# Group 2 of a dilated attention: scores, exponential and mask of eight heads in one piece, GpSimd's products with the inverse one step later

## The chip, the cores and the metric

One Trainium2 chip. The kernel runs on 8 cores, one batch element each, with no exchange between them. The time is that of the slowest core, in microseconds of the device. The traces are from the slowest core. A step is named n below, as in the code's main loop.

## The reference

An encoder block on x of shape (8, 2048, 1024). After an RMS norm one projection gives queries, keys, values, the input of a convolution and gate logits. Attention has three groups of eight heads (head size 64) with dilations 1, 4 and 16; a query sees the keys that lie at most 64 places away on its own strided sequence. The three groups are mixed by their log-sum-exp, which is the same as adding up numerators and denominators over the groups and dividing once:

```python
for g, (window, dilation) in enumerate(((128, 1), (512, 4), (2048, 16))):
    o_g, lse_g = dilated_window_attention(q[:, :, g], k[:, :, g], v[:, :, g],
                                          dilation, window // (2 * dilation))
mix = softmax(stack(lses), axis=0)
attn = sum(mix[..., None] * stack(outs), axis=0)
...
x = x + (g_a * y_a + g_b * y_b) @ w_out
h2 = rmsnorm(x, norm2_w)
gt, up = split(h2 @ w_ffn_in)
x = x + (silu(gt) * up) @ w_ffn_out
```

Here y_a is the attention's output after a projection, y_b that of a depthwise convolution of width 31 with a layer norm, and g_a and g_b are sigmoids of the gate logits.

## The kernel before

The kernel is written engine by engine: each engine has one list of instructions, in the order in which the code issues them, and semaphores connect them. The stages are the first norm with the convolution's input (to about 92 us), the attention's main loop (to about 487 us), the gates mixed with the convolution, the merge and the output projection, and the feed-forward network.

The main loop has one entry per 128 queries: 17 each in groups 0 and 1, and 16 in group 2, 50 in all (NE is 50). Entry e goes through the loop in several steps n, each engine doing its part of several entries in every step. In a step TensorE projects the keys of entry n (L307), then computes the scores of entry m = n-2 for the heads of half 1, projects the values of entry n-1, computes the scores of half 0, projects the queries of entry n+1, transposes the queries of entry n (L414) and the keys of entry n-1 (L423), and multiplies the weights of entry m with the values (L342, `weigh`). A projection is eight matmuls of 128x512. In the last steps the projections that have run out are replaced by gate matmuls (L354).

ScalarE, in step n, computes the inverse root of the queries' mean square (L636 and L638, `rms`), squares the keys (L675), exponentiates the scores of half 1 (L648, `expo`), does the keys' inverse root, exponentiates half 0, copies the values (L694) and squares the queries of entry n+1 (L701). In group 2 it then computes the inverse of the denominators of entry n-4 (L660, L661, L663, `inverse`). VectorE evacuates the transposes (L900, L905), sums squares (L880), adds up the products of entry n-3 (L873), scales queries and keys by their inverse roots (L887) and masks the exponentials (L1077, `mask`). GpSimd rotates queries and keys (L1113, L1114, L1116, `rope`, called the turn here) and, in groups 0 and 1, masks half 1. In group 2 it has no mask; it multiplies the numerators with the inverse (L1132, L1134, `finish`, called the products here) between the turn of the queries and that of the keys:

```python
for n in range(0, NE + 2):
    ...
    rope(n, qn[n % 2], n, 0, "rope_q")
    ...
    if 0 <= n - 4 < NE - 2 and ENT[n - 4][0] == 2:
        finish(ENT[n - 4][1])
    ...
    rope(i, kn[i % 2], NE + i, 2, "rope_k")
```

The inverse lies in one buffer (`rds[0]`) for the entries t = 0 to 14 of group 2. So `inverse` of entry t waits until the products of entry t-1 have read it:

```python
if 1 <= t < 15:
    e.wait_ge(sem("at_fin"), 2 * t)
```

In the last step, n = 51, GpSimd issues the loads of four blocks of gate weights (L1123) ahead of the products; TensorE needs the first of them for the gate matmuls that follow the loop.

## Time and profile before

| | us |
|---|---|
| median of 3 runs | 1215.09 |
| lowest and highest run | 1214.59, 1218.6 |
| time of the profiled execution | 1219.18 |
| span of its slowest core (core 3) | 1217.7 |
| spans of all cores | 1205.3 to 1217.7 |
| TensorE busy in the span of core 3 | 1143.2 |
| ScalarE, VectorE, GpSimd busy | 430.1, 637.2, 355.7 |

The profiled execution's own time is 1.5 us above the span of its slowest core. Busy time is a sum over stages that differ, so it doesn't tell what sets the time of one stage. In the timeline, every row has the start and the duration in us, the engine, the line, what is written and read, and in brackets the idle time ahead of it and what ended that. In the rows by stretch, the first figure is the length of the stretch, then come the busy times of TensorE, its weight load, VectorE, ScalarE and GpSimd with their instructions, the granted clock of TensorE (1.00 is full), and the DMA engines' share and rate.

### The profile page before, as it was taken

To read this page: it belongs to the slowest core of one execution; us is meant where nothing else is said; L and a number is where in the kernel's file an instruction comes from. 1 tells how busy PE (TensorE), PEld (TensorE's weight loads), DVE (VectorE), ACT (ScalarE), POOL (GpSimd) and SP (SyncE) were. 2 spreads that over 40 slices of the span, in tenths; PEclk is the share of its full clock that TensorE was granted. 3 is DMA by queue.
4 is the path that set the end of the run, shared out by engine and by line. 5 is a ranking of instruction groups with operands and counts; after the bars stand their busy time and mean duration, and the time that the engine had idled before them with its cause. 6 is when DMAs were issued, how large, how long until landed. Compare 5 with 4: busy or idle time off the path is not lost.

```text
span 1217.7 us, 19886 instructions; the slowest of 8 cores (1205.3 to 1217.7 us)
## 1 busy us (share of the span) xinstructions
PE 1143.2 (94%) x6352; PEld 556.6 (46%) x6352; DVE 637.2 (52%) x886; ACT 430.1 (35%) x758; POOL 355.7 (29%) x499
## 2 busy tenths in 40 slices
PE   4998999999999887898989997999999999999998
PEld 1344554455565554453434442444444444444443
DVE  5445777788888776369516664321242221432234
ACT  3635666566646665455521222211001111001100
POOL 1005766666654655334015341000000000000000
PEclk9899999999999999899989999999999999999999
DMA  9923220500020000502662239332201322100025
GB/s 202 227 49 51 38 49 2 105 2 1 2 45 2 1 1 1 81 10 44 108 126 61 78 85 210 56 58 53 52 1 22 57 52 44 18 1 1 1 78 199
DMA packets 39539, 69.16 MB, mean 57 GB/s; under 512 B 19984, under 2 KB 20624, under 8 KB 37136
## 3 DMA queue, kind: packets, MB, share of 16 engines
q0 software_dynamic: 11808, 38.34, 18.6%
q1 hardware_dynamic: 27632, 29.56, 8.6%
q8 instruction: 55, 0.90, 0.3%
q14 instruction: 44, 0.36, 0.1%
HBM read 93.64 MB, written 8.39 MB: 84 GB/s over the span
## 4 chain that ended last, share of the span: by engine, by line
PE 77%; DMA 6%; DVE 5%; POOL 3%; issue 3%; ACT 3%; SPq 3%; ACTq 0%; POOLq 0%; DVEq 0%
PE ps_all L307 17%; PE ps_all L580 12%; PE ps_all L564 12%; PE ps_all L558 12%; DMA arena<-xb 4%; PE ps_all L354 3%; PE ps_all L342 3%; PE ps_all L531 3%; SPq L252 2%; PE ps_all L503 2%; PE ps_all L497 2%; PE ps_all L327 1%; PE ps_all L295 1%; PE ps_all L414 1%; PE ps_all L309 1%
## 5 line engine op out<-in xcount | busy, mean ns | idle before, releaser
L307 PE MATMUL ps_all<-arena 128*128 128x512 bf16 x1112 | 267.6, 385 | 2.6 <-DVE arena L887 2.6
L1046 DVE TENSOR_TENSOR arena<-ps_all,arena 128x512 bf16<-128x512 f32 x88 | 60.8, 691 | 235.6 <-PE ps_all L564 235.6
L767 ACT ACTIVATE arena<-ps_all 128x512 f32<-128x512 f32 x88 | 52.5, 597 | 356.8 <-PE ps_all L558 356.7
L307 PEld LDWEIGHTS ps_all<-arena 128*128 128x128 bf16 x1112 | 123.0, 120 | 101.7 <-issue 17.0
L558 PE MATMUL ps_all<-arena 128*128 128x512 bf16 x704 | 166.3, 379 | 0.3 <-issue 0.3
L564 PE MATMUL ps_all<-arena 128*128 128x512 bf16 x704 | 166.3, 379 | 0.0
L580 PE MATMUL ps_all<-arena 128*128 128x512 bf16 x704 | 152.4, 379 | 0.0
L354 PE MATMUL ps_all<-arena 128*128 128x512 bf16 x480 | 108.2, 389 | 8.2 <-ACT arena L724 5.0
L1068 DVE TENSOR_TENSOR arena<-ps_all,arena 128x512 f32<-128x512 f32 x96 | 66.4, 691 | 85.7 <-PE ps_all L580 85.7
L558 PEld LDWEIGHTS ps_all<-arena 128*128 128x128 bf16 x704 | 68.9, 98 | 83.5 <-issue 0.8
L580 PEld LDWEIGHTS ps_all<-arena 128*128 128x128 bf16 x704 | 68.9, 98 | 83.1
L564 PEld LDWEIGHTS ps_all<-arena 128*128 128x128 bf16 x704 | 68.9, 98 | 83.0
L1222 POOL DMA_DIRECT2D arena<-w_fi x22 | 11.7, 532 | 292.8 <-PE ps_all L564 264.1
L648 ACT ACTIVATE arena<-ps_all 128x1024 bf16<-128x1024 f32 (+1 forms) x96 | 84.4, 879 | 20.8 <-PE ps_all L323 10.6
L1113 POOL TENSOR_TENSOR arena<-arena 128x128 f32<-128x128 bf16 x98 | 55.9, 571 | 93.0 <-DVE arena L887 89.8
L887 DVE TENSOR_TENSOR arena<-ps_all,arena 128x512 bf16<-128x512 f32 x98 | 67.7, 691 | 23.2 <-ACT arena L638 22.9
L354 PEld LDWEIGHTS ps_all<-arena 128*128 128x128 bf16 x480 | 47.7, 100 | 68.0 <-issue 14.4
L880 DVE TENSOR_REDUCE arena<-arena 128x8 f32<-128x512 bf16 x98 | 66.6, 679 | 17.5 <-ACT arena L675 16.2
L1077 DVE TENSOR_TENSOR arena<-arena,cm_sb 128x1024 bf16<-128x1024 bf16 (+1 forms) x64 | 56.2, 878 | 23.4 <-ACT arena L648 23.4
L1077 POOL TENSOR_TENSOR arena<-arena,cm_sb 128x1024 bf16<-128x1024 bf16 x32 | 68.1, 2127 | 0.0
L531 PE MATMUL ps_all<-arena 128*128 128x512 bf16 x256 | 59.5, 379 | 4.5 <-DVE arena L1021 4.4
L724 ACT ACTIVATE arena<-ps_all,vecs_sb 128x512 bf16<-128x512 f32 x64 | 43.1, 688 | 58.2 <-PE ps_all L354 48.7
(139 smaller groups left out, 1358.6 us busy)
## 6 DMA issues: line engine op xcount, KB each, us to landing
arena<-w_fi POOLq DMA_DIRECT2D x22, 512.0 KB, 5.1
arena<-w_a POOLq DMA_DIRECT2D x9, 1024.0 KB, 11.0
arena<-xb SPq DMA_DIRECT2D x32, 256.0 KB, 4.5
outT<-arena SPq DMA_DIRECT2D x32, 256.0 KB, 2.3
arena<-xb SPq DMA_DIRECT2D x3, 2048.0 KB, 13.5
arena<-w_fo POOLq DMA_DIRECT2D x22, 256.0 KB, 6.0
arena<-arena SPq DMA_DIRECT2D x128, 32.0 KB
arena<-w_g POOLq DMA_DIRECT2D x15, 256.0 KB, 4.4
```

The source lines that it names most:

```text
L307: mm = e.matmul(psb[bank], lhsT=hT[:, kc, toks], rhs=w[:, kc, :], start=(kc == 0), stop=(kc == 7))
L354: mm = e.matmul(psb[GBANK[k]], lhsT=gw_of[i][:, kc, :], rhs=hT[:, kc, tok(tb)], start=(kc == 0), stop=(kc == 7))
L531: mm = e.matmul(psb[4 + u % 2], lhsT=wo[:, c, kc, :], rhs=z[tb % 2][:, kc, :], start=(kc == 0), stop=(kc == 7))
L558: mm = e.matmul(psb[2 * (nf % 2)], lhsT=fiw[f % 6][:, 0, kc, :], rhs=h2[tb][:, kc, :], start=(kc == 0), stop=(kc == 7))
L564: mm = e.matmul(psb[2 * (nf % 2) + 1], lhsT=fiw[f % 6][:, 1, kc, :], rhs=h2[tb][:, kc, :], start=(kc == 0), stop=(kc == 7))
L580: mm = e.matmul(psb[4 + nd % 4], lhsT=fo[:, c * 128:(c + 1) * 128], rhs=aT[tb][:, fi, :], start=(fi == 0), stop=(fi == len(grp) - 1))
L648: e.activation(out=pv[:, :, :, 0:nq], in_=st[:, :, :, 0:nq], func=AF.Exp, scale=0.125).then_inc(sem("at_exp"), 1)
L880: e.tensor_reduce(out=ss[i % 2], in_=sq.rearrange("p (h c) -> p h c", h=8), axis=AX.X, op=ALU.add).then_inc(sem(rdsem), 1)
L887: e.tensor_tensor(out=out[i % 2].rearrange("p (h c) -> p h c", h=8), in0=psb[bank].rearrange("p (h c) -> p h c", h=8), in1=rb, op=ALU.mult ...
L1046: e.tensor_tensor(out=aT[tb][:, fi, :], in0=psb[2 * (nf % 2) + 1], in1=sgf[nf % 2], op=ALU.mult).then_inc(sem("ffn_a"), 1)
L1068: e.tensor_tensor(out=x1[tb][:, c, :], in0=psb[4 + nd % 4], in1=x1[tb][:, c, :], op=ALU.add).then_inc(sem("ffn_acc"), 1)
L1077: return e.tensor_tensor(out=pv, in0=pv, in1=mb, op=ALU.mult)
```

## The change

Groups 0 and 1 stay as they are. In group 2 the eight score matmuls (128 columns each) are issued in one place, where half 1 stood, into the same two PSUM banks; ScalarE reads both banks in one ACTIVATE of 1024 elements a partition, and VectorE masks all 1024 in one instruction. `at_st` and `at_exp` then rise by 2 at once. GpSimd's products with the inverse are issued one step later than before; the inverse itself stays where it is, and so does its wait for `at_fin`. The products of entry 13, which the loop no longer reaches, are issued behind the loop.

```diff
+    ptj = [bv(B_P, 4096).rearrange("p (s x c) -> p s x c", s=2, x=2)[:, :, i, 0:512] for i in range(2)]
...
+        def scores2(m):
+            i = KI[m]
+            s0 = (m % 8) * 128
+            for pr in range(4):
+                for hh in range(2):
+                    rows = slice(64 * hh, 64 * hh + 64)
+                    mm = e.matmul(psb[4 + hh][:, pr * 128:pr * 128 + 128], lhsT=kT[i % 2][rows, pr, :], rhs=qT[rows, pr, s0:s0 + 128],
+                                  start=True, stop=True)
+            mm.then_inc(sem("at_st"), 2)
...
-                scores(m, 1)
+                if g == 2:
+                    scores2(m)
+                else:
+                    scores(m, 1)
...
-            if am and HASK[m]:
+            if am and HASK[m] and ENT[m][0] < 2:
                 e.wait_ge(sem("at_exp"), 2 * KI[m] + 1)
                 scores(m, 0)
...
-                    e.wait_ge(sem("mask_d"), ENT[m][1] + 1)
+                    e.wait_ge(sem("mask_a"), KI[m + 1])
...
+        def expo2(m):
+            i = KI[m]
+            e.wait_ge(sem("at_st"), 2 * i + 2)
+            e.wait_ge(sem("at_a"), m)
+            e.wait_ge(sem("at_b"), m)
+            e.activation(out=ptj[i % 2].rearrange("p s (h c) -> p h s c", h=2),
+                         in_=ps_all[:, 4 * 512:6 * 512].rearrange("p (h s c) -> p h s c", h=2, s=2),
+                         func=AF.Exp, scale=0.125).then_inc(sem("at_exp"), 2)
...
             if 0 <= m < NE and ENT[m][0] == 2:
-                mask(e, m, 1).then_inc(sem("mask_d"), 1)
+                e.wait_ge(sem("at_exp"), 2 * KI[m] + 2)
+                pv = ptj[KI[m] % 2].rearrange("p s (h c) -> p s h c", h=4)
+                mb = mask_of(m).rearrange("p (o u n) -> p o u n", o=1, u=1).broadcast_to([128, 2, 4, 128])
+                e.tensor_tensor(out=pv, in0=pv, in1=mb, op=ALU.mult).then_inc(sem("mask_a"), 1)
...
-            if 0 <= m < NE and HASK[m]:
+            if 0 <= m < NE and HASK[m] and ENT[m][0] < 2:
                 mask(e, m, 0).then_inc(sem("mask_a"), 1)
...
-            if 0 <= n - 4 < NE - 2 and ENT[n - 4][0] == 2:
+            if 0 <= n - 5 < NE - 2 and ENT[n - 5][0] == 2:
                 e.wait_ge(sem("rope_q"), min(n + 1, NE))
-                finish(ENT[n - 4][1])
+                finish(ENT[n - 5][1])
...
+        finish(13)
```

The order of the instructions shows the same in three places. First ScalarE, in one step of the middle of group 2, from the inverse root of the queries to the next inverse. Each row has the line, the operation, what it writes and reads, and the semaphores for which it waits. Before:

```order
L636 ACTIVATE arena<-arena,cf_sb 128x8 [waits s_red_q,s_sc_q]
L638 ACTIVATE arena<-arena 128x8 [waits s_ln_q]
L675 ACTIVATE arena<-ps_all 128x512 [waits s_k_mm,s_red_k]
L648 ACTIVATE arena<-ps_all 128x512 [waits s_at_st,s_at_b]
L636 ACTIVATE arena<-arena,cf_sb 128x8 [waits s_red_k,s_sc_k]
L638 ACTIVATE arena<-arena 128x8 [waits s_ln_k]
L648 ACTIVATE arena<-ps_all 128x512 [waits s_at_st,s_at_a]
L694 ACTIVATE arena<-ps_all 128x4x2x64 [waits s_v_mm,s_at_b,s_at_a]
L701 ACTIVATE arena<-ps_all 128x512 [waits s_q_mm,s_red_q]
L660 ACTIVATE arena<-arena 64x512 [waits s_acc_a,s_acc_b,s_at_fin]
```

And now; the lines have moved, L649 and L651 are the inverse roots, L697 and L725 the squares, L668 the exponential, L718 the copy of the values, and L682 is the first instruction of the inverse:

```order
L649 ACTIVATE arena<-arena,cf_sb 128x8 [waits s_red_q,s_sc_q]
L651 ACTIVATE arena<-arena 128x8 [waits s_ln_q]
L697 ACTIVATE arena<-ps_all 128x512 [waits s_k_mm,s_red_k]
L668 ACTIVATE arena<-ps_all 128x2x2x256 [waits s_at_st,s_at_a,s_at_b]
L649 ACTIVATE arena<-arena,cf_sb 128x8 [waits s_red_k,s_sc_k]
L651 ACTIVATE arena<-arena 128x8 [waits s_ln_k]
L718 ACTIVATE arena<-ps_all 128x4x2x64 [waits s_v_mm,s_at_b,s_at_a]
L725 ACTIVATE arena<-ps_all 128x512 [waits s_q_mm,s_red_q]
L682 ACTIVATE arena<-arena 64x512 [waits s_acc_a,s_acc_b,s_at_fin]
```

One exponential stands where the first of two stood, ahead of the keys' inverse root, and the inverse still waits for `at_fin`, which the products raise.

Next VectorE in such a step, from the adding up of half 1 (L873) over the scaling of the queries (L887) to that of the keys and the last mask (L1077). Before:

```order
L873 TENSOR_TENSOR arena<-ps_all,arena 128x512 [waits s_at_b,s_acc_b,s_at_fin]
L887 TENSOR_TENSOR arena<-ps_all,arena 128x512 [waits s_ln_qr,s_t_q]
L880 TENSOR_REDUCE arena<-arena 128x8 [waits s_sq_k,s_ln_k]
L1077 TENSOR_TENSOR arena<-arena,cm_sb 128x512 [waits s_at_exp]
L873 TENSOR_TENSOR arena<-ps_all,arena 128x512 [waits s_at_a,s_acc_a,s_at_fin]
L887 TENSOR_TENSOR arena<-ps_all,arena 128x512 [waits s_ln_kr,s_t_k]
L1077 TENSOR_TENSOR arena<-arena,cm_sb 128x512 [waits s_at_exp]
```

And now, with L897 the adding up, L911 the scaling, L904 the sum of squares and L942 the mask:

```order
L897 TENSOR_TENSOR arena<-ps_all,arena 128x512 [waits s_at_b,s_acc_b,s_at_fin]
L911 TENSOR_TENSOR arena<-ps_all,arena 128x512 [waits s_ln_qr,s_t_q]
L904 TENSOR_REDUCE arena<-arena 128x8 [waits s_sq_k,s_ln_k]
L942 TENSOR_TENSOR arena<-arena,cm_sb 128x2x512 [waits s_at_exp]
L897 TENSOR_TENSOR arena<-ps_all,arena 128x512 [waits s_at_a,s_acc_a,s_at_fin]
L911 TENSOR_TENSOR arena<-ps_all,arena 128x512 [waits s_ln_kr,s_t_k]
```

The second mask is gone, and the first covers both halves.

Last GpSimd at the end of the loop, from the turn of the last keys on. Before (L1132 and L1134 are the products, L1123 the loads of gate weights):

```order
L1113 TENSOR_TENSOR arena<-arena 128x128 [waits s_at_fin,s_sc_k,s_rope_k]
L1114 TENSOR_TENSOR arena<-arena 128x128
L1116 TENSOR_TENSOR arena<-arena 128x8x16 [waits s_rope_km]
L1132 TENSOR_TENSOR arena<-arena 64x4x128 [waits s_rope_q,s_fin_rd]
L1134 TENSOR_TENSOR arena<-arena 64x4x128 [waits s_at_fin]
L1123 DMA arena<-w_g 128x1024 [waits s_at_fin,s_v_mm]
L1123 DMA arena<-w_g 128x1024 [waits s_v_mm] x3
L1132 TENSOR_TENSOR arena<-arena 64x4x128 [waits s_rope_q,s_fin_rd]
L1134 TENSOR_TENSOR arena<-arena 64x4x128 [waits s_at_fin]
```

And now (L1159 and L1161 are the products, L1150 the loads):

```order
L1140 TENSOR_TENSOR arena<-arena 128x128 [waits s_at_fin,s_sc_k,s_rope_k]
L1141 TENSOR_TENSOR arena<-arena 128x128
L1143 TENSOR_TENSOR arena<-arena 128x8x16 [waits s_rope_km]
L1159 TENSOR_TENSOR arena<-arena 64x4x128 [waits s_rope_q,s_fin_rd]
L1161 TENSOR_TENSOR arena<-arena 64x4x128 [waits s_at_fin]
L1150 DMA arena<-w_g 128x1024 [waits s_at_fin,s_v_mm]
L1150 DMA arena<-w_g 128x1024 [waits s_v_mm] x3
L1159 TENSOR_TENSOR arena<-arena 64x4x128 [waits s_rope_q,s_fin_rd]
L1161 TENSOR_TENSOR arena<-arena 64x4x128 [waits s_at_fin]
L1159 TENSOR_TENSOR arena<-arena 64x4x128 [waits s_at_fin,s_fin_rd]
L1161 TENSOR_TENSOR arena<-arena 64x4x128 [waits s_at_fin]
```

The rows look the same, but each pair of products belongs to the entry before the one that it belonged to, and so waits for an inverse of the step before; one more pair stands at the end.

## Rows read from the trace of the kernel before

**Rows 1.** The page, part 1: busy time, share of the span, instructions of each engine
```profile
PE 1143.2 (94%) x6352; PEld 556.6 (46%) x6352; DVE 637.2 (52%) x886; ACT 430.1 (35%) x758; POOL 355.7 (29%) x499
```

**Rows 2.** Busy time of each engine by step (14 stretches asked, 371 to 490 us)
```profile
371.02:377.85 6.83, 6.83 (x51) 4.41 (x49) 5.91 (x11) 3.78 (x10) 1.71 (x4) 1.00 0.00 0
377.85:387.52 9.67, 7.19 (x51) 4.39 (x49) 7.17 (x11) 7.34 (x16) 5.87 (x9) 1.00 0.01 2
...
404.50:412.03 7.53, 7.53 (x50) 4.47 (x49) 5.56 (x10) 3.77 (x9) 4.16 (x8) 0.91 0.01 2
...
472.59:481.77 9.18, 7.56 (x47) 3.67 (x46) 3.55 (x7) 3.57 (x6) 2.88 (x5) 0.91 0.00 0
```

**Rows 3.** The waits from 371 to 478 us: total, times, longest
```profile
POOL arena L1132 <- ACT arena L663: 29.6, 11, 4.9
...
PE ps_all L414 <- POOL arena L1116: 14.4, 6, 2.5
PEld ps_all L323 <- issue: 9.9, 26, 0.4
```

**Rows 4.** Timeline of the first stalled step: start, duration, engine, line
```profile
380.17 1.28 POOL L1132 TENSOR_TENSOR arena<-arena 64x512 bf16<-64x512 f32 x1 [4.42 <-ACT arena L663]
...
381.59 1.27 POOL L1134 TENSOR_TENSOR arena<-arena 64x512 bf16<-64x512 f32 x1
...
383.13 0.43 POOL L1113 TENSOR_TENSOR arena<-arena 128x128 f32<-128x128 bf16 x1 [0.26 <-POOL arena L1134]
...
384.08 0.45 POOL L1116 TENSOR_TENSOR arena<-arena 128x128 bf16<-128x128 f32 x1
...
385.63 0.45 POOL L1116 TENSOR_TENSOR arena<-arena 128x128 bf16<-128x128 f32 x1
...
386.44 0.38 PE L414 MATMUL ps_all<-cm_sb,arena 128*128 128x128 bf16 x4 [2.48 <-POOL arena L1116]
```

**Rows 5.** Timeline at 373 us: the scaling and the turn behind it
```profile
373.18 0.69 DVE L887 TENSOR_TENSOR arena<-ps_all,arena 128x512 bf16<-128x512 f32 x1
...
374.07 0.43 POOL L1113 TENSOR_TENSOR arena<-arena 128x128 f32<-128x128 bf16 x1 [2.87 <-DVE arena L887]
```

**Rows 6.** Timeline at 412 us: ScalarE from the inverse to the scaling
```profile
412.07 0.63 ACT L660 ACTIVATE arena<-arena 64x512 f32<-64x512 f32 x1
...
413.45 0.63 ACT L663 ACTIVATE arena<-arena 128x512 f32<-128x512 f32 x1
...
413.98 0.28 ACT L636 ACTIVATE arena<-arena,cf_sb 128x8 f32<-128x8 f32 x1
...
414.22 1.27 POOL L1132 TENSOR_TENSOR arena<-arena 64x512 bf16<-64x512 f32 x1 [4.86 <-ACT arena L663]
...
414.74 0.69 DVE L887 TENSOR_TENSOR arena<-ps_all,arena 128x512 bf16<-128x512 f32 x1 [0.53 <-ACT arena L638]
```

**Rows 7.** Timeline at 258 us: VectorE's 1024-wide mask beside GpSimd
```profile
258.42 2.13 POOL L1077 TENSOR_TENSOR arena<-arena,cm_sb 128x1024 bf16<-128x1024 bf16 x1
...
260.11 0.98 DVE L1077 TENSOR_TENSOR arena<-arena,cm_sb 128x1024 bf16<-128x1024 bf16 x1 [0.56 <-ACT arena L648]
...
260.50 0.88 POOL L1113 TENSOR_TENSOR arena<-arena 128x128 f32<-128x128 bf16 x1
```

**Rows 8.** TensorE's timeline at the end of the attention
```profile
478.98 1.89 PE L354 MATMUL ps_all<-arena,gx_sb 128*128 128x512 bf16 x8 [1.39 <-ACT arena L694]
...
486.66 0.38 PE L342 MATMUL ps_all<-arena 128*128 128x128 bf16 x4 [0.77 <-DVE arena L1077]
490.29 10.08 PE L354 MATMUL ps_all<-arena 128*128 128x512 bf16 x36 [3.24 <-DMA arena<-w_g]
```

**Rows 9.** Timeline of all engines over the same place
```profile
484.28 2.18 POOL L1123 DMA_DIRECT2D arena<-w_g  x4 [0.60 <-POOL arena L1134]
...
489.38 4.20 POOL L1134 TENSOR_TENSOR arena<-arena 64x512 bf16<-64x512 f32 x1
...
490.29 23.03 PE L354 MATMUL ps_all<-arena 128*128 128x512 bf16 x96 [3.24 <-DMA arena<-w_g]
```

More of the change, by code:

```diff
@@ L321, in scores @@
                     s0 = (m % 8) * 128
-                    if g == 2 or m % 8 == 7:
+                    if m % 8 == 7:
                         mm = e.matmul(out[:, 0:128], lhsT=kT[i % 2][rows, pr, :], rhs=qT[rows, pr, s0:s0 + 128], start=True, stop=True)
-                        if g < 2:
-                            mm = e.matmul(out[:, 128:256], lhsT=kT[i % 2][rows, pr, :], rhs=qT[rows, pr, 0:128], start=True, stop=True)
+                        mm = e.matmul(out[:, 128:256], lhsT=kT[i % 2][rows, pr, :], rhs=qT[rows, pr, 0:128], start=True, stop=True)
                     else:
@@ L675, in scalar @@
                 e.activation(out=sq_k, in_=psb[1], func=AF.Square).then_inc(sem("sq_k"), 1)
-            if am:
+            if am and ENT[m][0] == 2:
+                expo2(m)
+            elif am:
                 expo(m, 1)
@@ L679, in scalar @@
                 rms(n, KI[n], "ln_k", "red_k", "sc_k", ss_k, rs_k)
-            if am:
+            if am and ENT[m][0] < 2:
                 expo(m, 0)
```

## The prediction

> **What bounds the kernel now.** The page comes first: TensorE is busy for 1143.2 of 1217.7 us, so what can be won is idle time of TensorE, or time in which it runs slower [rows 1]. Next the attention's last part, cut at the start of each step on TensorE. A step without a stall takes 6.83 us, with TensorE busy for all of it [rows 2]. From the step at 377.85 us on, every second step is a long one, up to the one that ends at 472.59 us. These are 11 steps, n = 39 to 49, and together they take 472.59 - 377.85 = 94.74 us, or 8.61 each. At 6.83 they would take 75.1, so 19.6 us are lost there. The list of waits names the cause: TensorE's transposes of the queries (L414) wait 14.4 us in 6 stalls for the turn on GpSimd (L1116), and GpSimd's products (L1132) wait 29.6 us for the inverse on ScalarE [rows 3]. The rest is the clock and the start after a stall: the step at 404.50 us has no stall and takes 7.53 us at a granted clock of 0.91, 0.70 more than one at 1.00 [rows 2].
>
> The timeline of the first stalled step shows the chain. The products run from 380.17 to 382.86 us, the turn of the keys starts at 383.13, that of the queries ends at 386.08, and TensorE goes on at 386.44 [rows 4]. GpSimd is only late because its products wait for an inverse that ScalarE computes at the end of the same step, so that both turns are queued behind them.
>
> **The products one step later.** GpSimd no longer waits for the inverse of the step that it is in, and the 14.4 us go. But the inverse has one buffer. Inverse t waits for the products t-1, and these now run in the same step as inverse t, behind the turn of that step's queries. That turn waits for the scaling on VectorE, the scaling for the inverse root on ScalarE, and this is queued behind inverse t-1. So there is a new loop, once round per step:
>
> - from the start of inverse t-1 to the start of the inverse root: 412.07 to 413.98, 1.91 us [rows 6];
> - from there to the start of the scaling: 413.98 to 414.74, 0.76 [rows 6];
> - from the start of the scaling to that of the turn: 373.18 to 374.07, 0.89 [rows 5];
> - the turn, three instructions: 383.13 to 384.53, 1.40 with nothing beside it [rows 4];
> - from the turn to the products: no row shows this hand-over; that from the products to the turn is 382.86 to 383.13, so 0.27 [rows 4];
> - the products: 380.17 to 382.86, 2.69 [rows 4];
> - from the products back to ScalarE: the other way, from the inverse's end (413.45 + 0.63 = 414.08) to the products (414.22), takes 0.14, so 0.15 [rows 6].
>
> That is 8.07 us. Now the mask: VectorE gets to it just behind the scaling and the sum of squares, when GpSimd is in the turn. In groups 0 and 1, where the mask already has 1024 elements, the first instruction of a turn beside it takes 0.88 us [rows 7] against 0.43 without it [rows 4]. I add these 0.45 and get 8.52, say 8.5 us a step. The range for the step is from 8.07, if the mask misses the turn, to 8.97, if two instructions are hit.
>
> The Trainium skill ("SBUF — State Buffer", Who interferes with whom) says that a VectorE instruction with two inputs in SBUF and a GpSimd instruction that reads SBUF exclude each other, and that the later one stands still until the first is through. By that rule a mask that has got in holds the turn for its own remaining length; the mask in the row runs from 260.55, when GpSimd's own mask ends, to 261.09, so 0.54 us and a step of 8.6 instead of 8.5. The trace agrees in kind: the instruction that was held took 0.88.
>
> **What TensorE does in it.** Its own step is 6.83 us. The weight load waits 0.38 us ahead of each of the two places with scores (9.9 us in 26 times) [rows 3], and one place is left. Most of this lies under matmuls still running, so between 0 and 0.38 a step is saved; I take 0.1, for a step of 6.7, near the lower end because TensorE shows as busy throughout. TensorE then has 1.8 us to spare in a step of 8.5. The inverse of entry 0 has no one to wait for, so the loop begins with n = 40: n = 39 takes 6.7, the 10 steps n = 40 to 49 take 85, in all 91.7 against 94.74. That wins 3.0 us. The steps n = 36 to 38 win 0.1 each, 0.3.
>
> **Exponential and mask.** Costed at nothing for the rest: one ACTIVATE and one mask of double width in place of two save a fixed part each, on engines that have 1 us or more to spare in a step of 8.5 (VectorE is busy for 7.2 and ScalarE for 7.3 even in the long steps, with two masks of which one is held by GpSimd [rows 2]). If that cover went, they would cost what they exceed 8.5 by. The keys' inverse root is queued behind the whole exponential now, and the scaling of the keys behind the whole mask; the turn of the keys waits for that, but it is the last thing that GpSimd does in a step, and TensorE wants its result only late in the next.
>
> **The end of the loop.** Here GpSimd issued the four loads of gate weights at 484.28, behind products that had waited for ScalarE, 11.7 us after the step that began at 472.59 [rows 9]. TensorE was done at 487.04 [rows 8] and stood until the first block had landed, at 490.29: 3.25 us. Afterwards the products ahead of the loads belong to inverse 11 and not 12. In the loop's terms the products of entry 10 end 1.5 us after the start of step 50 (the last turn ends 1.44 ahead of it, by 386.08 to 387.52 [rows 2, 4], and 2.96 later the products are through); inverse 11 follows 0.15 later, its products 2.15 after its start and for 2.7, and the loads 0.6 behind them: 7.1 us after the start of the step, 4.6 earlier than before. That covers the 3.25. Step 50 also loses the wait of 1.39 us for the copy of the values, which stood behind the second exponential [rows 8]; of this I count 1.15, the rest staying as a hand-over. So the gates start 4.4 us earlier against the start of step 50. What comes behind must not be late: TensorE needs the sigmoid behind the products of entry 13 for its tenth gate, five gates of 1.73 us after the restart, so at 472.59 + 13.3 + 8.65 = 494.5 us on the old scale. These products, drawn out to 4.20 us beside VectorE's long instruction, end at 493.58 [rows 9], and a sigmoid comes on top; but the last inverse moves up with the single exponential, by about the 1.2 counted above. It holds by about 1 us.
>
> Behind the old stall 36 matmuls took 10.08 us [rows 8]; the other 60 of the 96 took 23.03 - 10.08 = 12.95, or 0.216 each [rows 9]. So the first 36 lost 10.08 - 7.77 = 2.3 us to the clock. With the stall shorter I take half, 1.15, and keep 0 and 2.3.
>
> **The sum.** 3.0 + 0.3 + 4.4 + 1.15 = 8.9 us. On the profiled execution's own time, 1219.18, that is 1210.3. This execution is 4.1 us above the median of the runs shown; taking the same 8.9 from the median gives 1215.1 - 8.9 = 1206.2, rounded to 1206. What follows the loop is a chain of gates, convolution and layer norm that starts from TensorE, so it moves along with it.
>
> **The rivals.**
>
> *The loop doesn't bind.* If the products got through ahead of ScalarE's need, the steps would go at TensorE's 6.7 us: 11 x (8.61 - 6.7) = 21.0, with 5.9 from the rest 26.9, so 1188. Against it stands the sum above, all but two hand-overs from rows; for it only that 8.07 would have to be wrong by 1.4. Chance 0.09.
>
> *GpSimd's part of the loop grows.* The mask could hold the turn twice, and the products too, as VectorE's long instruction did at 489.38 (4.20 instead of 1.27). With 9.2 us a step the loop costs 92 + 6.7 = 98.7, 4.0 more than before, and the end wins 5.9: 1213, no change that can be measured. Chance 0.14.
>
> *Slower, by the clock.* Before, TensorE stands once in two steps, and every other of these stalls draws a slow step, 0.70 us. Afterwards it stands in every step. A slow step of 0.70 more hides in the 1.8 to spare. It decides from 1.8 + 0.9 = 2.7 us more a step on, when the gain of 8.9 is eaten up as well. With two thirds of each step's work at 1.2 GHz instead of 2.4, the step is 6.7 x 1.67 = 11.2, so 10 x 2.7 = 27 more: 1233. For it speaks that the drops come behind stalls; against it that a stall of 1.8 is shorter than 2.4 and that only every other of these had a drop. The Trainium skill ("TensorE: Matmul & The Clock Gate", HAM oscillation — how this bites in real kernels) describes a loop with a wait in every turn that finds the clock low again each time; this is that case, and the trace so far shows it in half of the stalls. Chance 0.07.
>
> **How the numbers follow.** The forecast, a loop of 8.07 to 8.97 us on ScalarE, VectorE and GpSimd, has 0.70. Its own range is 1201 (8.07: 4.5 more) to 1211 (8.97: 4.5 less); with the clock's 1.15 either way 1200 to 1212. For 8 in 10 I add the rival with no change and the half between here and the fast one: 1197 to 1214. A measurement of this kernel tells a change of 0.3%, 3.6 us, from none. Faster by more: most of the 0.70 and the 0.09, 0.77. Within it: 0.14. Slower: 0.07 and a little for what I don't see, 0.09.
>
> **What would show it.** In the profile after: the wait of L414 for GpSimd shrinks to some tenths, and in its place the queries' projection waits for the scaling on VectorE, about 1.2 us in each step, and ScalarE's inverse for the products (L1161) in every step. The steps are all alike, near 8.5 us, instead of 6.8 and 9.6 in turn. The wait of TensorE for the gate weights is gone. Steps of 6.7 us without a wait on ScalarE would prove me wrong, as would a granted clock under 0.8 in these steps.

## The result, and the profile after

The changed kernel is faster: the ratio of its time to that of the kernel before is 0.9911, with a 95% interval of 0.9895 to 0.9927. On the median of 1215.1 us that is 10.8 us, where 8.9 were forecast, and 1204.3 us against a forecast of 1206. Its profiled execution took 1205.7 us, with a span of 1204.2 us on its slowest core (core 2), against 1219.18 and 1217.7 before.

Taken over all six runs its median is 1217.15 us, above the forecast's upper end of 1214, because three of the six ran with a die at a lower clock, for which the forecast had no term, as did half of the runs of the kernel before beside them (median over six 1232.8), and the ratio leaves all these out.

TensorE's steps in group 2 answer to [rows 2]; the columns are the same. The steps shown are n = 39, 40, 41 and 49, from the transposes of the queries of one step to those of the next, and last the stretch from the start of step 50 to the gates:

```profile
378.39:384.96 6.57, 6.57 (x49) 4.45 (x48) 5.54 (x9) 5.43 (x11) 2.87 (x7) 1.00 0.00 1
384.96:393.29 8.33, 7.07 (x50) 4.35 (x49) 6.05 (x10) 5.46 (x12) 5.45 (x9) 1.00 0.01 4
393.29:401.52 8.23, 7.07 (x49) 4.36 (x49) 6.04 (x10) 5.42 (x12) 5.35 (x9) 1.00 0.00 0
...
459.15:467.38 8.23, 7.02 (x49) 3.97 (x50) 6.06 (x10) 5.40 (x11) 5.35 (x9) 1.00 0.00 0
468.53:482.45 13.92, 9.49 (x72) 4.88 (x69) 7.21 (x10) 7.87 (x12) 10.05 (x12) 1.00 0.43 69
```

From n = 36 to n = 39 a step takes 6.57 us, and TensorE is busy for all of it. From n = 40 on all steps are alike: one of 8.33 and nine of 8.23 or 8.24 us. Nothing is left of the long and short steps in turn. The granted clock is 1.00 in each of them, where the step at 404.50 us before had 0.91.

The waits from 385 to 468 us, as in [rows 3] with total, times and longest:

```profile
ACT arena L682 <- POOL arena L1161: 20.3, 10, 2.1
POOL arena L1140 <- DVE arena L911: 19.8, 10, 2.0
...
PE ps_all L308 <- DVE arena L911: 8.7, 9, 1.1
...
PE ps_all L427 <- issue: 1.8, 10, 0.2
```

L682 is the inverse on ScalarE, L1161 the second of the two products, L1140 the first instruction of a turn, L911 the scaling, L308 a projection and L427 the transposes of the queries. TensorE waits 8.7 us for the scaling in nine places and 1.8 us at the transposes, instead of 14.4 us for the turn in six. And ScalarE's inverse, which waited for no products before, now waits for them in each of ten steps, 2.0 us each time.

One round of the loop, in the timeline of the step at 420 us, answers to [rows 4 to 6]:

```profile
420.61 0.63 ACT L682 ACTIVATE arena<-arena 64x512 f32<-64x512 f32 x1 [2.05 <-POOL arena L1161]
...
422.52 0.28 ACT L649 ACTIVATE arena<-arena,cf_sb 128x8 f32<-128x8 f32 x1
...
423.28 0.69 DVE L911 TENSOR_TENSOR arena<-ps_all,arena 128x512 bf16<-128x512 f32 x1 [1.62 <-ACT arena L651]
...
424.18 0.43 POOL L1140 TENSOR_TENSOR arena<-arena 128x128 f32<-128x128 bf16 x1 [1.97 <-DVE arena L911]
...
424.65 0.89 DVE L942 TENSOR_TENSOR arena<-arena,cm_sb 128x1024 bf16<-128x1024 bf16 x1
...
425.14 0.72 POOL L1143 TENSOR_TENSOR arena<-arena 128x128 bf16<-128x128 f32 x1
...
426.07 1.27 POOL L1159 TENSOR_TENSOR arena<-arena 64x512 bf16<-64x512 f32 x1 [0.20 <-POOL arena L1143]
...
427.48 1.28 POOL L1161 TENSOR_TENSOR arena<-arena 64x512 bf16<-64x512 f32 x1
...
428.85 0.63 ACT L682 ACTIVATE arena<-arena 64x512 f32<-64x512 f32 x1 [2.06 <-POOL arena L1161]
```

From the inverse at 420.61 to the next at 428.85 are 8.24 us, the length of the step. The parts: 1.91 to the inverse root, 0.76 to the scaling, 0.90 to the turn, 1.68 for the turn, 0.21 to the products, 2.69 for these, and 0.09 back to the inverse.

The end of the loop answers to [rows 8, 9]. First all engines:

```profile
475.69 2.18 POOL L1150 DMA_DIRECT2D arena<-w_g  x4 [0.60 <-POOL arena L1161]
...
479.34 1.26 POOL L1161 TENSOR_TENSOR arena<-arena 64x512 bf16<-64x512 f32 x1
479.92 1.23 DVE L942 TENSOR_TENSOR arena<-arena,cm_sb 128x1024 bf16<-128x1024 bf16 x1 [2.74 <-ACT arena L668]
...
481.51 0.38 PE L352 MATMUL ps_all<-arena 128*128 128x128 bf16 x4 [2.93 <-DVE arena L942]
```

The loads of gate weights (L1150) go out at 475.69, 7.2 us after the start of step 50, against 11.7 before. TensorE no longer waits for them. It is held by something else instead: the wide mask of the last entry (L942) starts while the second of the products is running and takes 1.23 us, and the last `weigh` (L352) waits 2.93 us for it. Of these 2.93 us, 1.02 are the wide exponential ahead of the mask and 1.23 the mask. Then the gates on TensorE:

```profile
482.45 17.81 PE L364 MATMUL ps_all<-arena 128*128 128x512 bf16 x74
```

They begin 13.92 us after the start of step 50, against 17.70 before. The first 96 of them take 22.56 us, against 23.03 before [rows 9].

### The profile page after: what moved, and what is told of

It reads as the page before. It is cut to its first block, busy times and chain, and to the rows that moved or that the text cites. A ratio compares the mean times of both kernels' runs of the same rounds, so it can differ in the third digit from the quotient of the medians.

```text
span 1204.2 us, 19805 instructions; the slowest of 8 cores (1193.6 to 1204.2 us)
## 1 busy us (share of the span) xinstructions
PE 1134.8 (94%) x6352; PEld 553.0 (46%) x6352; DVE 633.6 (53%) x870; ACT 428.1 (36%) x742; POOL 354.6 (29%) x499
## 4 chain that ended last, share of the span: by engine, by line
PE 80%; POOL 6%; DMA 5%; ACT 4%; issue 3%; DVE 3%; ACTq 0%; POOLq 0%; DVEq 0%; SPq 0%
PE ps_all L308 15%; PE ps_all L593 13%; PE ps_all L577 13%; PE ps_all L571 12%; PE ps_all L364 8%; DMA arena<-xb 4%; PE ps_all L544 3%; PE ps_all L352 3%; PE ps_all L510 2%; PE ps_all L516 2%; POOL arena L1161 2%; POOL arena L1159 2%; PE ps_all L327 1%; PE ps_all L296 1%; PE ps_all L310 1%
## 5 line engine op out<-in xcount | busy, mean ns | idle before, releaser
L308 PE MATMUL ps_all<-arena 128*128 128x512 bf16 x1112 | 265.1, 383 | 11.3 <-DVE arena L911 11.3
L308 PEld LDWEIGHTS ps_all<-arena 128*128 128x128 bf16 x1112 | 123.0, 120 | 112.2 <-issue 27.7
L1250 POOL DMA_DIRECT2D arena<-w_fi x22 | 11.7, 533 | 292.0 <-PE ps_all L577 262.7
L1140 POOL TENSOR_TENSOR arena<-arena 128x128 f32<-128x128 bf16 x98 | 55.3, 564 | 116.2 <-DVE arena L911 113.3
L911 DVE TENSOR_TENSOR arena<-ps_all,arena 128x512 bf16<-128x512 f32 x98 | 67.6, 689 | 36.4 <-ACT arena L651 36.4
L904 DVE TENSOR_REDUCE arena<-arena 128x8 f32<-128x512 bf16 x98 | 66.5, 679 | 14.5 <-ACT arena L697 13.3
L661 ACT ACTIVATE arena<-ps_all 128x1024 bf16<-128x1024 f32 x64 | 65.3, 1021 | 9.4 <-PE ps_all L327 8.0
L1245 POOL TENSOR_TENSOR arena<-arena 128x512 bf16<-128x512 f32 x32 | 40.5, 1267 | 49.3 <-DVE arena L1031 49.2
```

Source lines behind the costliest of these rows:

```text
L308: mm = e.matmul(psb[bank], lhsT=hT[:, kc, toks], rhs=w[:, kc, :], start=(kc == 0), stop=(kc == 7))
L661: e.activation(out=pv[:, :, :, 0:nq], in_=st[:, :, :, 0:nq], func=AF.Exp, scale=0.125).then_inc(sem("at_exp"), 1)
L904: e.tensor_reduce(out=ss[i % 2], in_=sq.rearrange("p (h c) -> p h c", h=8), axis=AX.X, op=ALU.add).then_inc(sem(rdsem), 1)
L911: e.tensor_tensor(out=out[i % 2].rearrange("p (h c) -> p h c", h=8), in0=psb[bank].rearrange("p (h c) -> p h c", h=8), in1=rb, op=ALU.mult ...
```

## The experiments

Ten more kernels were run. The ratio is always to the kernel before, run beside them on the same chip. The length of a step is read in the timeline between two transposes of queries, for n = 40 to 49.

| kernel | ratio (95%) | steps n = 40 to 49, us |
|---|---|---|
| changed | 0.9911 (0.9895 to 0.9927) | 8.33, then 8.23 to 8.24 |
| changed, two inverse buffers | 0.9804 (0.9790 to 0.9819) | 6.61 to 7.04, mean 6.80 |
| products one step later alone | 0.9915 (0.9900 to 0.9930) | 8.14 to 8.29 |
| pieces in one alone | 0.9977 (0.9967 to 0.9988) | 6.75 to 9.32 in turn |
| before, two inverse buffers | 1.0012 (0.9999 to 1.0025) | 6.95 to 9.63 in turn |
| changed, mask last | 0.9909 (0.9892 to 0.9925) | 8.07, then 8.22 to 8.24 |
| before, loads early | 0.9970 (0.9957 to 0.9983) | 6.96 to 9.44 in turn |
| changed, products first | 0.9839 (0.9825 to 0.9853) | 6.72 to 7.98, mean 7.36 |
| changed, shared scratch | 0.9931 (0.9918 to 0.9945) | 8.41, 8.31, 8.76, then 8.28 to 8.30 |
| two buffers and later products, two pieces | 0.9853 (0.9839 to 0.9866) | 6.78 to 7.72, mean 7.20 |
| changed, mask of 8 elements | 0.9881 (0.9863 to 0.9899) | 7.78, then 7.95 to 7.98 |

### A second buffer for the inverse

The room (2 KB a partition) comes from letting the turns of queries and keys share their scratch, and from the spare end of the arena.

```diff
-            rd = rds[1 if t == 15 else 0]
+            rd = rds[1 if t == 15 else 2 * (t % 2)]
...
-            if 1 <= t < 15:
-                e.wait_ge(sem("at_fin"), 2 * t)
+            if 2 <= t < 15:
+                e.wait_ge(sem("at_fin"), 2 * (t - 1))
```

> The changed kernel with a second buffer for the inverse: entries of even and odd number in group 2 write different ones, and inverse t waits for the products t-2. The room comes from letting the two turns share their scratch, which costs a wait of GpSimd for itself. The output stays the same. Theory (the single buffer closes a loop ScalarE, VectorE, GpSimd of 8.24 us): the ten steps n = 40 to 49 fall from 8.24 to 6.6 to 6.9 us, ScalarE's inverse no longer waits for the products, and the ratio to the kernel before goes from 0.991 to 0.979 to 0.982. Rival (GpSimd or VectorE is simply full, or the clock sets the step): the steps stay above 7.8 us and the ratio at 0.989 to 0.992.

The ratio is 0.9804, inside what the theory gave and outside what the rival gave. The ten steps, 6.61 to 7.04 us, reach a little beyond the 6.6 to 6.9 expected. The two longest waits of ScalarE and TensorE's weight load that are left in the same stretch (L728 is the square of the queries, L339 the scores):

```profile
ACT arena L728 <- PE ps_all L311: 7.4, 10, 0.9
...
PEld ps_all L339 <- issue: 4.2, 11, 0.4
```

The wait of the inverse for the products is gone, and so is TensorE's wait for the scaling. Two steps of this kernel, with the columns of [rows 2]:

```profile
412.78:419.80 7.02, 7.02 (x50) 4.54 (x49) 6.05 (x10) 5.96 (x13) 5.64 (x9) 1.00 0.00 1
420.63:427.43 6.80, 6.80 (x49) 4.42 (x49) 5.88 (x10) 5.45 (x11) 5.60 (x9) 1.00 0.01 4
```

TensorE is busy from end to end: 7.02 of 7.02 and 6.80 of 6.80. It sets the step again, as far as busy time shows; the mean of 6.80 is still 0.23 us over the 6.57 of n = 36 to 39, and that rest was not taken apart. This is the fastest kernel of the study, at 1193.9 us in the median of its runs.

Because the buffer came with shared scratch, that was run alone as a control, with one inverse buffer:

```diff
+                if KI[n] >= 1:
+                    e.wait_ge(sem("rope_k"), KI[n])
                 rope(n, qn[n % 2], n, 0, "rope_q")
...
-                rope(i, kn[i % 2], NE + i, 2, "rope_k")
+                e.wait_ge(sem("rope_q"), n + 1)
+                rope(i, kn[i % 2], NE + i, 0, "rope_k")
```

> Control for the second buffer: the changed kernel with the scratch shared by the two turns and GpSimd's waits for itself, but one inverse buffer. Theory: the extra waits lie where GpSimd is idle, the steps stay at 8.24 and the ratio at 0.990 to 0.992. Rival (the gain of the second buffer came from the other order of waits): ratio under 0.988.

It came out at 0.9931, a little worse than expected, with steps of mostly 8.3 us. The ten steps together are 1.1 us longer than in the changed kernel, out of some 2.4 us by the ratio; where the rest lies isn't shown. So the gain doesn't come from the sharing. Between this control and the kernel with two buffers lie 0.9931 - 0.9804 = 1.3% or 15.4 us, and the ten steps, which together went from 83.5 to 68.0 us, are all of it.

And the second buffer without the later products, with the same edit on the kernel before:

> The kernel before with the second buffer for the inverse and the scratch shared by the two turns, the products where they were. Theory: before the change the buffer holds nobody, the turns are queued behind products that wait for the inverse of the same step; the pattern of 6.8 and 9.6 us stays, ratio 0.998 to 1.003. Rival (the second buffer alone is worth as much as with the later products): ratio under 0.99.

The ratio is 1.0012, no change. The waits from 385 to 465 us are the old ones, GpSimd's products (L1135) for the inverse and the transposes (L417) for the turn:

```profile
POOL arena L1135 <- ACT arena L666: 20.8, 9, 5.3
...
PE ps_all L417 <- POOL arena L1119: 12.8, 6, 2.7
```

So the buffer, with the shared scratch that it needs, brings nothing while the products wait for the inverse of their own step. Once they don't, it brings 15 us against the control with the same scratch, and 13 us (0.9911 - 0.9804) against the changed kernel.

### One part of the change at a time

The products one step later, the rest as before:

```diff
-            if 0 <= n - 4 < NE - 2 and ENT[n - 4][0] == 2:
+            if 0 <= n - 5 < NE - 2 and ENT[n - 5][0] == 2:
...
-                finish(ENT[n - 4][1])
+                finish(ENT[n - 5][1])
...
+        finish(13)
```

> The kernel before with the products of GpSimd one step later and nothing else. Theory: the loop comes with the later products alone; the steps are all alike at 8.1 to 8.3 us, a little under or at those of the changed kernel, because the two narrow masks hold the turn for less than the wide one. The loads of the gate weights come early too. Ratio to the kernel before 0.992 to 0.995. Rival (the pieces in one bring the gain): steps of 6.8 and 9.6 us in turn stay and the ratio is above 0.998.

With 0.9915, just under the 0.992 expected, it does what the whole change does. The loop is there too: the turn (L1113) waits for the scaling (L887), and the inverse (L660) for the products (L1134), ten times:

```profile
POOL arena L1113 <- DVE arena L887: 18.2, 9, 2.3
...
ACT arena L660 <- POOL arena L1134: 16.0, 10, 1.9
```

Scores, exponential and mask in one piece, the products where they were:

```diff
-            if 0 <= n - 5 < NE - 2 and ENT[n - 5][0] == 2:
+            if 0 <= n - 4 < NE - 2 and ENT[n - 4][0] == 2:
...
-                finish(ENT[n - 5][1])
+                finish(ENT[n - 4][1])
...
-        finish(13)
```

> The changed kernel with the products back in the step where they were before: scores, exponential and mask in one piece are the only change. Theory: steps of 6.6 and 9.3 to 9.6 us in turn, TensorE again waits about 2.4 us for the turn in every second step, the stall for the gate weights is back; ratio 0.996 to 0.999. Rival (the pieces in one bring the gain): ratio 0.993 or less.

The ratio is 0.9977, 2.8 us, with the waits of the kernel before:

```profile
POOL arena L1159 <- ACT arena L685: 25.1, 10, 5.0
...
PE ps_all L427 <- POOL arena L1143: 12.3, 5, 2.7
```

The steps n = 36 to 38 take 6.57 us instead of 6.83, and behind them long and short steps take turns as before.

What the pieces in one are worth once the loop is open was asked with the two edits above on the kernel before (later products, second buffer), scores, exponential and mask in halves:

> The kernel before with the products one step later and the second inverse buffer, but scores, exponential and mask in two halves as before. It asks what the pieces in one are worth once the loop is open and TensorE sets the step. Theory (TensorE's own step of 6.57 against 6.83 us counts then): steps of 6.8 to 7.1 us, ratio to the kernel before 0.982 to 0.986, some 3 us over the kernel with one piece and two buffers (0.980). Rival (the halves are as good, since ScalarE and VectorE have time): ratio 0.981 or less.

The ratio is 0.9853 against 0.9804 with the pieces in one. That is 6 us by the ratios, but the two were measured beside different runs of the kernel before; their own medians, 1198.59 and 1193.92, are 4.7 us apart. About 3 were expected, and steps of 6.8 to 7.1. The ten steps take 7.20 us on the mean against 6.80, which makes 4.0, and the four ahead of them 6.83 against 6.57, which makes 1.0. The end gives some of this back: the first 96 gate matmuls take 20.88 us here and 22.25 in the kernel with the pieces in one. So in the steps not only the work that TensorE saves (0.26 us a step) counts. The turn (L1116) waits for the scaling (L890), 9.9 us in ten times, and the square of the queries (L704) for the projection:

```profile
POOL arena L1116 <- DVE arena L890: 9.9, 10, 1.6
...
ACT arena L704 <- PE ps_all L310: 6.3, 10, 0.8
```

Why the halves delay the scaling more was not taken apart further.

### The mask beside GpSimd

First the mask moved behind the scaling of the keys:

```diff
-            if 0 <= m < NE and ENT[m][0] == 2:
-                e.wait_ge(sem("at_exp"), 2 * KI[m] + 2)
...
             if 0 <= m < NE and HASK[m] and ENT[m][0] < 2:
                 mask(e, m, 0).then_inc(sem("mask_a"), 1)
+            if 0 <= m < NE and ENT[m][0] == 2:
+                e.wait_ge(sem("at_exp"), 2 * KI[m] + 2)
```

> The changed kernel with VectorE's wide mask moved behind the scaling of the keys, so that it no longer lies beside the turn of the queries. In the changed kernel's trace the third instruction of that turn takes 0.72 us beside the mask against 0.46. Theory (the mask's hold on GpSimd is a term of the loop): the turn falls to 1.41 us and the steps from 8.24 to 7.97, ratio to the kernel before 0.988 to 0.990; but if the mask holds the products in its new place, the step stays at 8.2 and the turn alone shows the term. Rival (the hold costs nothing, the loop is set otherwise): the turn gets shorter, nothing holds the products, and the step stays at 8.24.

The step stays at 8.22 to 8.24 us and the ratio at 0.9909. The timeline says why (L948 is the mask in its new place, L1159 and L1161 the products, L685 and L682 the inverse):

```profile
423.25 0.46 POOL L1143 TENSOR_TENSOR arena<-arena 128x128 bf16<-128x128 f32 x1
...
423.92 1.26 POOL L1159 TENSOR_TENSOR arena<-arena 64x512 bf16<-64x512 f32 x1 [0.20 <-POOL arena L1143]
...
424.19 1.53 DVE L948 TENSOR_TENSOR arena<-arena,cm_sb 128x1024 bf16<-128x1024 bf16 x1
...
425.32 1.54 POOL L1161 TENSOR_TENSOR arena<-arena 64x512 bf16<-64x512 f32 x1
...
426.95 0.63 ACT L682 ACTIVATE arena<-arena 64x512 f32<-64x512 f32 x1 [2.06 <-POOL arena L1161]
```

The turn's third instruction is down to 0.46 us, but the second of the products takes 1.54 instead of 1.27. The mask now waits for the first of the products, takes 1.53 us for that, and then holds the second. The 0.27 us have moved from the turn to the products, which stand in the same loop. This run alone doesn't tell the theory from the rival, so a second one took the hold away. It masks 8 of 1024 elements, so group 2's weights are not masked:

```diff
-                e.tensor_tensor(out=pv, in0=pv, in1=mb, op=ALU.mult).then_inc(sem("mask_a"), 1)
+                e.tensor_tensor(out=pv[:, 0:1, 0:1, 0:8], in0=pv[:, 0:1, 0:1, 0:8], in1=mb[:, 0:1, 0:1, 0:8], op=ALU.mult).then_inc(sem("mask_a"), 1)
```

> The changed kernel in which group 2's mask is applied to 8 of 1024 elements only, so the banded weights of group 2 are not masked and the output differs. It measures the mask's hold on GpSimd by itself. Theory (the hold is a term of the loop): the third instruction of the turn falls from 0.72 to 0.46 us, the products stay at 1.27 each, and the steps fall from 8.24 to 7.97 us; ratio 0.987 to 0.990. Rival (the step is set otherwise): 8.24 stays.

```profile
407.05 0.36 DVE L942 TENSOR_TENSOR arena<-arena,cm_sb 128x8 bf16<-128x8 bf16 x1
...
407.52 0.46 POOL L1143 TENSOR_TENSOR arena<-arena 128x128 bf16<-128x128 f32 x1
...
408.19 1.26 POOL L1159 TENSOR_TENSOR arena<-arena 64x512 bf16<-64x512 f32 x1 [0.20 <-POOL arena L1143]
...
409.59 1.27 POOL L1161 TENSOR_TENSOR arena<-arena 64x512 bf16<-64x512 f32 x1
...
410.96 0.63 ACT L682 ACTIVATE arena<-arena 64x512 f32<-64x512 f32 x1 [1.78 <-POOL arena L1161]
```

The turn's third instruction takes 0.46 us, the products 1.26 and 1.27, and the steps are 7.95 to 7.98 us. The ratio is 0.9881, inside the 0.987 to 0.990 expected. So the hold is a term of the loop, and it is worth 8.23 - 7.96 = 0.27 us a round.

### The products ahead of the turn

Here the inverse has its single buffer, and the loop is opened by order alone:

```diff
+            if 0 <= n - 5 < NE - 2 and ENT[n - 5][0] == 2:
+                e.wait_ge(sem("rope_q"), min(n, NE))
+                finish(ENT[n - 5][1])
             if 0 <= n < NE:
                 e.wait_ge(sem("sc_q"), n + 1)
                 rope(n, qn[n % 2], n, 0, "rope_q")
...
-            if 0 <= n - 5 < NE - 2 and ENT[n - 5][0] == 2:
-                e.wait_ge(sem("rope_q"), min(n + 1, NE))
-                finish(ENT[n - 5][1])
```

> The changed kernel with one buffer, but GpSimd's products ahead of the turn of the queries instead of behind it. Theory (the loop closes through the turn): inverse, products and back are now 2.15 + 2.69 + 0.1 = 4.9 us, so ScalarE's inverse waits for no products any more, though the buffer is single; the turn is pushed back instead in those steps in which the products run late, steps of 6.7 and 7.8 us in turn, 7.2 on the mean, ratio 0.982 to 0.985. Rival (the single buffer as such costs the time): steps stay at 8.0 or more, ratio 0.990 or more.

The ratio is 0.9839, as expected, and 8.7 us better than the changed kernel without a byte more of memory. The steps are 7.36 us on the mean, where 7.2 were expected. The timeline shows the inverse (L682) at 430.15 us, 2.4 us after the products ahead of it ended at 427.77; it waits for them no more. What is left in this step is a stall of 0.66 us at the transposes, which wait for a turn that the products have pushed back:

```profile
423.48 0.47 POOL L1143 TENSOR_TENSOR arena<-arena 128x128 bf16<-128x128 f32 x1
...
424.31 0.64 ACT L685 ACTIVATE arena<-arena 128x512 f32<-128x512 f32 x1
...
425.09 1.27 POOL L1159 TENSOR_TENSOR arena<-arena 64x512 bf16<-64x512 f32 x1 [1.14 <-ACT arena L685]
...
426.50 1.27 POOL L1161 TENSOR_TENSOR arena<-arena 64x512 bf16<-64x512 f32 x1
...
428.04 0.57 POOL L1140 TENSOR_TENSOR arena<-arena 128x128 f32<-128x128 bf16 x1 [0.27 <-POOL arena L1161]
...
430.04 0.38 PE L427 MATMUL ps_all<-cm_sb,arena 128*128 128x128 bf16 x4 [0.66 <-POOL arena L1143]
...
430.15 0.63 ACT L682 ACTIVATE arena<-arena 64x512 f32<-64x512 f32 x1
```

So it is not the single buffer as such that costs the time, but the single buffer with its reader queued behind the turn.

### The end of the loop

```diff
-            if n == NE + 1:
+            if n == NE:
                 for i in range(1, 5):
                     load_g(i)
```

> The kernel before with nothing but the four loads of gate weights issued one step earlier, ahead of the products of entry 12. It measures the term of the loop's end by itself. Theory: the stall of 3.25 us ahead of the gates goes, a part of the 2.3 us that the clock cost behind it comes back, the steps of 6.8 and 9.6 us stay; the gain is 3.3 to 5.5 us, ratio 0.9955 to 0.9973. Rival (what is won there is lost again at the gates, since the sigmoids wait for the products of entry 13): ratio above 0.999.

The ratio is 0.9970, or 3.6 us, with 2.1 to 5.2 us in the interval. TensorE's timeline, first the stall in the loop, which is still there, then the last `weigh` and the gates:

```profile
475.08 0.47 PE L414 MATMUL ps_all<-cm_sb,arena 128*128 128x128 bf16 x4 [2.29 <-POOL arena L1116]
...
490.91 0.38 PE L342 MATMUL ps_all<-arena 128*128 128x128 bf16 x4 [0.78 <-DVE arena L1077]
491.14 9.22 PE L354 MATMUL ps_all<-arena 128*128 128x512 bf16 x42
```

The gates follow at once where 3.24 us were lost before, and the first 42 of them take 9.22 us, which is 42 x 0.216 and the end of the last. The first 96 take 20.88 us instead of 23.03, so what the clock had cost behind that stall, 2.15 us, came back whole. From the start of step 50 the gates begin 14.51 us later (476.63 to 491.14) instead of 17.70. By the trace that makes 3.2 and 2.15, so 5.3 us, just beyond the interval.

## What failed in the prediction, and what held

**The step that failed** is the size of one term of the sum, the mask's hold on the turn. It was put at 0.45 us a round and measured 0.27. With two hand-overs that were 0.06 too long each, it made the round 8.52 us instead of 8.24, and so the stretch n = 39 to 49 was forecast to win 3.0 us where it won 5.5. The loop itself, as a mechanism, was forecast rightly. Three smaller terms were off too, two of them the other way, as told below, so that the total of 8.9 against 10.8 us is nearer than its parts.

**The stall that goes.** As forecast: the waits of TensorE for the turn, 14.4 us, are gone, and the runs with one part of the change each show that the later products did it.

**The loop that comes.** As forecast in its parts, its order and its place. It begins with n = 40, and the one round in the timeline has the seven parts of the sum. The second buffer opens it and wins what it held.

**The size of the loop** was 8.24 us instead of 8.52. Of the 0.28, the mask's hold makes 0.18: 0.45 was taken from a turn that began beside a mask, and 0.27 was measured. The hand-over from the turn to the products makes 0.06 (0.21 instead of 0.27), and that back to ScalarE another 0.06 (0.09 instead of 0.15); these two were the ones that no row showed. From the transposes of n = 38 to those of n = 49 the kernel before took 470.93 - 376.96 = 93.97 us and the changed one 467.38 - 378.39 = 88.99. That is a gain of 5.0. At the borders that the forecast used, the starts of the steps, the kernel before took the 94.74 us from 377.85 to 472.59, and the changed one 6.70 us for n = 39 and 82.54 for the ten steps, 379.29 to 468.53, in all 89.24. The forecast had 6.7 and 85. So the gain there is 5.5 us where 3.0 had been put in.

The hold was taken too large because it depends on how the two instructions lie against each other. In the row from which 0.45 came, the turn starts at 260.50 and the mask ends at 261.09, so 0.59 us of the mask are left [rows 7]. In the changed kernel the mask starts at 424.65 us, while the turn's second instruction is running, and ends at 425.54; the third begins at 425.14, 0.15 us after the second has ended. So 0.40 us of the mask are left, and the hold is 0.26. Both holds are what is left of the mask less 0.14. In the kernel with two buffers, in six of the ten rounds the mask starts just ahead of the turn's second instruction. Its timeline (L945 is the mask, L1143, L1144 and L1146 the turn):

```profile
425.14 0.43 POOL L1143 TENSOR_TENSOR arena<-arena 128x128 f32<-128x128 bf16 x1 [0.24 <-POOL arena L1146]
425.49 0.69 DVE L945 TENSOR_TENSOR arena<-arena,cm_sb 128x1024 bf16<-128x1024 bf16 x1
425.53 0.94 POOL L1144 TENSOR_TENSOR arena<-arena 128x128 f32<-128x128 bf16 x1
...
426.61 0.46 POOL L1146 TENSOR_TENSOR arena<-arena 128x128 bf16<-128x128 f32 x1
```

There 0.65 us of the mask are left, and the instruction takes 0.94 instead of 0.43, a hold of 0.51, again 0.14 less. In these six rounds the hold is 0.44 to 0.53; in the other four the mask starts just behind the second instruction, and the third is held by 0.26, as in the changed kernel. The rule of the Trainium skill that was weighed ("SBUF — State Buffer", Who interferes with whom) has the later instruction wait until the first is through. The trace agrees in kind, with those 0.14 us less in every place. For the loop the run with the mask of 8 elements decides for 0.27.

**TensorE's own step** was off as well: 6.57 us, not 6.7. One place with scores less is worth 0.26 us, not 0.1. In the four steps n = 36 to 39, in which nothing else binds, that makes 1.0 us where 0.4 had been put in.

**The end of the loop.** The loads came early and the stall went, as forecast. But the gates start 13.92 us after step 50 and not 13.3. The wide mask of the last entry falls beside the second of the products and takes 1.23 us instead of 0.69, and the last `weigh` needs it whole. The difference of 0.54 is near the 0.6 us by which the gates are late, though no run takes it away by itself. So the term was 3.8 us, not 4.4.

**The clock.** The first 96 gate matmuls took 22.56 us at a mean granted clock of 0.93, where the kernel with the loads alone early took 20.88. So 1.7 us are still lost, and 0.5 came back instead of 1.15. Before, they took 23.03, so 2.15 us were lost; the forecast's 2.3 had counted the end of the last matmul in. In two runs nothing was lost there, 20.88 us each (loads early, and two buffers and later products in two pieces), in the changed kernel and in those with two buffers, with the later products alone, with shared scratch and with the products first it was 0.9 to 1.7; what decides that isn't shown. In the steps themselves the granted clock stayed at 1.00, so the slow rival did not come: stalls of 1.0 us in every step didn't lower it, where it had fallen behind three of six stalls of about 2.4. The loop that the Trainium skill describes in the place cited for this rival waits longer in each turn than this one did, so it was not that case.

The parts add up: from the transposes of n = 35 (356.46 and 358.68) to the start of step 50 (472.59 and 468.53) 116.13 - 109.85 = 6.3 us, of which 5.5 lie in n = 39 to 49 and 0.8 in n = 36 to 38. With 3.8 and 0.5 from the end that makes 10.6, near the 10.8 of the ratio.

**The rivals.** That the loop doesn't bind was refuted by ten waits of the inverse of 2.0 us each. That it grows to 9.2 was refuted by the step of 8.23. The price of the first, 26.9 us, is near what the second buffer brings (23.8 us against the kernel before).

**Exponential and mask in one piece** had been costed at nothing but 0.1 us a step. They are worth nothing under the loop: 0.9915 without them against 0.9911 with them. Alone they bring 2.8 us, and with the loop open 5 to 6 us.

## What to carry to other kernels

Work moved one step later takes its reader's place in the queue with it. Before moving it, go round every buffer that the moved work reads and ask what now stands between the last read and the next write. If that way leads through other engines and back, its sum is a lower bound of the new step. Here it could be added up from rows before anything was run, to within 0.3 us. A second buffer, or the reader put ahead of the work that closes the circle, opens it.

An edit that measures as nothing has not been shown useless: the second buffer gave a ratio of 1.001 alone and 1.1% behind the other edit, and the pieces in one gave 0.0% under the loop and 0.4 to 0.5% without it. Test it again after each change of what binds.

## What the runs showed of the hardware

How long VectorE's mask holds a GpSimd instruction depends on how they lie. It takes 0.69 us for 1024 elements with nothing beside it. In the rounds of the changed kernel, of the kernel with two buffers, of that with the mask last and of that with the later products alone, and in groups 0 and 1 of the kernel before, a GpSimd instruction that started while a mask was running took longer by the part of the mask that was left at its start, less 0.12 to 0.15 us: 0.45 with 0.59 left, 0.51 with 0.65, 0.27 with 0.40, 0.19 with 0.33 (a mask of 512 elements), and 0.01 with 0.15. A mask of 1024 elements that started while a GpSimd instruction ran ended some 0.54 us after that instruction. So a gap of 0.15 us between two GpSimd instructions shortens the hold by as much. Moving the mask from the turn to the products changed nothing in the sum, as both leave such a gap.

TensorE's granted clock stayed at 1.00 through ten steps with a stall of some 1.0 us in each. In the kernel before it was 0.90 or 0.91 in the long step with the stall and in the next step at three of the six stalls of about 2.4 us, and 1.00 at the other three.
